# DeltaNet preparation: the chunk inverse built from compact 32x32 blocks, with the last level as a corner

**Profile.** One profiled execution on the slowest core, in us unless ns is written; L12 is line 12 of the kernel. 1 busy time (PEld: TensorE's weight loads), 2 busy tenths in 40 slices (PEclk: granted clock), 3 DMA queues, 4 the chain that ended last, 5 costly groups with the idle time before them and its releaser, 6 DMA issues. The chain is left out here.

```text
span 3133.5 us, 58196 instructions
## 1 busy us (share of the span) xinstructions
PE 2872.8 (92%) x20886; PEld 1412.8 (45%) x20887; DVE 1488.8 (48%) x2869; ACT 834.4 (27%) x1553; POOL 1121.7 (36%) x1028
## 2 busy tenths in 40 slices
PE   7999898989999999999988999989889989877896
PEld 3654566864543333333323654658745323222232
DVE  2442644854544444444436443628645434333345
ACT  2232552122212222222225232541122212212222
POOL 0020565431045555555521020556221544433440
PEclk8999999999999999999989999999999999998998
DMA  6100540023449999899959100410135699999946
GB/s 248 57 25 8 192 151 7 4 89 136 164 145 353 365 363 360 335 395 397 361 184 374 54 31 35 166 37 4 70 112 221 245 417 412 406 411 410 408 174 247
DMA packets 121597, 671.65 MB, mean 214 GB/s; under 512 B 25336, under 2 KB 47224, under 8 KB 79552
## 3 DMA queue, kind: packets, MB, share of 16 engines
q1 hardware_dynamic: 78560, 569.33, 46.6%
q0 software_dynamic: 38528, 84.02, 7.3%
q10 hardware_dynamic: 4320, 15.73, 1.3%
HBM read 619.64 MB, written 84.93 MB: 225 GB/s over the span
## 5 line engine op out<-in xcount | busy, mean ns | idle before, releaser
L2387 PE MATMUL psum<-arena 128*64 x1792 | 816.7, 610 | 67.1 <-DVE arena L2483 67.1
L2389 PE MATMUL psum<-arena 128*64 128x512 f32 x1792 | 816.8, 610 | 0.0
L2350 POOL DMA_INDIRECT arena<-h,arena x456 | 523.4, 1148 | 405.2 <-DVE arena L1649 281.8
L2387 PEld LDWEIGHTS psum<-arena 128*64 128x64 f32 x1792 | 241.7, 140 | 553.1 <-issue 553.1
L2409 PE MATMUL psum<-arena 128*64 x896 | 408.1, 599 | 12.2 <-DVE arena L2490 12.2
L828 PE MATMUL psum<-arena 128*128 128x480 f32 (+3 forms) x1088 | 401.6, 526 | 7.1 <-ACT arena L654 4.3
L2411 PE MATMUL psum<-arena 128*64 128x512 f32 x896 | 408.1, 599 | 0.0
L828 PEld LDWEIGHTS psum<-arena 128*128 128x128 f32 x1088 | 208.0, 194 | 180.3 <-issue 167.9
L2439 ACT ACTIVATE arena<-psum 128x256 f32<-128x256 f32 x112 | 42.9, 383 | 899.0 <-PE psum L2389 899.0
L2409 PEld LDWEIGHTS psum<-arena 128*64 128x64 f32 x896 | 123.8, 138 | 270.8 <-issue 270.8
L2451 ACT COPY arena<-arena 128x2048 f32 x114 | 216.9, 1903 | 104.5 <-DMA arena<-in_w_gu 93.1
(11 more groups left out here) (363 smaller groups left out, 3943.7 us busy)
## 6 DMA issues: line engine op xcount, KB each, us to landing
arena<-in_w_gu SPq DMA_DIRECT2D x130, 2048.0 KB, 12.2
arena<-in_w_dn SPq DMA_DIRECT2D x130, 1024.0 KB, 16.9
arena<-in_ada SPq DMA_DIRECT2D x24, 2048.0 KB, 8.8
arena<-y_routed SPq DMA_DIRECT2D x40, 1024.0 KB, 15.4
arena<-in_w_gdn SPq DMA_DIRECT2D x6, 1536.0 KB, 12.4
arena<-in_w_out SPq DMA_DIRECT2D x2, 4096.0 KB, 14.2
arena<-in_w_tok SPq DMA_DIRECT2D x4, 1920.0 KB, 7.7
arena<-h,arena POOLq DMA_INDIRECT x464
```

The source lines that it names most:

```text
L2350: nc.gpsimd.indirect_dma_start(xg[:, u % 2, b], None, h2_quads, bass.IndirectOffsetOnAxis(ap=idx[:, u, b:b + 1], axis=0), bounds_check=QUA ...
L2387: nc.tensor.matmul(psum[half(0), 2 + r, :], xT[:, r, rows_of(k, 0)], W[:, bass.ds(at + k * 2 * DE, 2 * DE)], start=(k == 0), stop=(k == DK ...
L2389: last = nc.tensor.matmul(psum[half(1), 2 + r, :], xT[:, r, rows_of(k, 1)], late_gu[:, k * 2 * DE:(k + 1) * 2 * DE], start=(k == 0), stop= ...
```

**Timings so far.**

| | before |
|---|---|
| time, median of 3 | 3132.72 us (3129.33 to 3139.34) |
| span of the profiled execution | 3133.5 us |
| TensorE busy | 2872.8 us (92%) |
| VectorE busy | 1488.8 us (48%) |
| GpSimd busy | 1121.7 us (36%) |
| ScalarE busy | 834.4 us (27%) |
| mean granted TensorE clock | 0.968 |
| products of `lower` (L1378), TensorE busy | 99.0 us, 2880 instructions |
| products of `correct` (L1388), TensorE busy | 92.8 us, 2880 instructions |

**Reference program.**

```python
GDN_HEADS = 6; GDN_DK = GDN_DV = 64; GDN_CHUNK = 64      # 512 latent and 256 context tokens, float32
    decay = jnp.exp(jnp.where(incl, gc[..., :, None] - gc[..., None, :], -jnp.inf))
    k_beta = k * beta[..., None]
    lower = jnp.where(strict, jnp.einsum('bhnid,bhnjd->bhnij', k_beta, k) * decay, 0.0)
    rhs = jnp.concatenate([v * beta[..., None], k_beta * jnp.exp(gc)[..., None]], axis=-1)
    sol = lax.linalg.triangular_solve(jnp.eye(C, dtype=f32) + lower, rhs,
                                      left_side=True, lower=True, unit_diagonal=True)
    u, w = sol[..., :dv], sol[..., dv:]
```

**Change tried.** Levels 1 to 4 never mix rows of different 32x32 blocks, so they now work on the 32x32 diagonal blocks alone, kept compactly for both directions in one array of 12 blocks (`Tc`, `Uc`, `X`, `Wc`). Each product is 32x32 by 32x32 in one of four diagonal places of the array; there are twice as many products in a level as before (48 for each tile instead of 24). The VectorE operations of a level handle both directions at once, at 128x384 instead of twice 128x384, and one semaphore stands for both directions. Level 5 has only the off-diagonal 32x32 corner of each 64x64 block to fill: 24 products of 32x32 for each of the two steps, a negating copy on VectorE, and no subtraction. ScalarE gets new copies: it collects the diagonal blocks (`own_blocks`), writes them back into the full 64x64 form (`diagonal`) and writes the corner (`corners`), four copies each, on 32 partitions. GpSimd makes the first level in one pair of operations for both directions, and clears the full array once. `solve` and all the rest stay as they were.

```diff
+    j, n = i[:, None] % QUAD, np.arange(QUAD)[None, :]
+
+    def level(d, v):
+        w = 1 << v
+        return (j // (2 * w) == n // (2 * w)) & ((j // w) % 2 == 1 - d) & ((n // w) % 2 == d)
+
+    parts["first"] = np.concatenate([level(1 - d, 0) for d in range(2)], 1)
+    parts["level"] = np.concatenate([level(d, v) for v in range(1, LAST) for d in range(2)], 1)
+    parts["unit"] = j == n
...
-                X = sbuf(st, "Xl", [P, 4, GW])
-                DT = sbuf(st, "DT", [P, 3, 2, GW])
+                X = sbuf(st, "Xl", [P, 2, CW32])
+                Wc = sbuf(st, "Wc", [P, 2, CW32])
+                Uc = sbuf(st, "Uc", [P, 2, CW32])
+                Tc = sbuf(st, "Tc", [P, 3, CW32])
+                DT = sbuf(st, "DT", [P, 2, 2, GW])
...
+                quad = lambda x: slice(QUAD * x, QUAD * x + QUAD)
+                own = lambda x: slice(QUAD * (x % 2), QUAD * (x % 2) + QUAD)
+                ubank = lambda G, d: 4 + 2 * (G % 2) + d
+                lbank = lambda G: 4 + 2 * (G % 2)
+                piece = lambda d, q, m: slice((GH * d + 3 * q + m) * QUAD, (GH * d + 3 * q + m + 1) * QUAD)
+                corner = lambda q, m: slice((3 * q + m) * QUAD, (3 * q + m + 1) * QUAD)
+                part = lambda q, m, a: slice((3 * q + m) * CHUNK + a * QUAD, (3 * q + m) * CHUNK + (a + 1) * QUAD)
+                by_dir = lambda ap: ap.rearrange("p (d h n) -> p d h n", d=2, n=QUAD)
+                each = lambda ap: ap.rearrange("p (d n) -> p d n", d=2).unsqueeze(2).to_broadcast([P, 2, GH, QUAD])
                 nth = lambda G, v: LAST * (G // 2) + v
+                nth4 = lambda G, v: (LAST - 1) * (G // 2) + v
                 blk = lambda q, m: slice((3 * q + m) * CHUNK, (3 * q + m + 1) * CHUNK)
                 v6 = lambda ap: ap.rearrange("p (b n) -> p b n", n=CHUNK)
-                b6 = lambda ap: ap.unsqueeze(1).to_broadcast([P, GH, CHUNK])
                 two = lambda ap: ap.rearrange("p (q x) -> p q x", q=2)
...
+                        def own_blocks(H):
+                            act.wait_ge(lt_done, 2 * H + 2)
+                            if H >= 2:
+                                act.wait_ge(first_done, H - 1)
+                            for x in range(QUADS):
+                                nc.scalar.copy(by_dir(Wc[quad(x), H % 2]),
+                                               WT[quad(x), H].rearrange("p d (h n) -> p d h n", n=CHUNK)[:, :, :, own(x)]).then_inc(wc_done, 1)
+
+                        def diagonal(G):
+                            act.wait_ge(t_done[G % 2], nth4(G, LAST - 2) + 1)
+                            for x in range(QUADS):
+                                nc.scalar.copy(DT[quad(x), G % 2].rearrange("p d (h n) -> p d h n", n=CHUNK)[:, :, :, own(x)],
+                                               by_dir(Tc[quad(x), G % 3])).then_inc(full_done, 1)
+
+                        def corners(G):
+                            act.wait_ge(t_prod[G % 2], nth(G, LAST - 1) + 1)
+                            for x in range(QUADS):
+                                d = x % 2
+                                nc.scalar.copy(v6(DT[quad(x), G % 2, d])[:, :, own(1 - d)],
+                                               psum[quad(x), lbank(G), 0:GH * QUAD].rearrange("p (h n) -> p h n", n=QUAD)).then_inc(full_done, 1)
+
                         gates(0)
+                        own_blocks(0)
                         take_q(0)
...
                                 gates(G + 1)
+                                own_blocks(G + 1)
                                 take_q(G + 1)
+                            if a == 0 and G:
+                                diagonal(G - 1)
+                            if a == 1 and G:
+                                corners(G - 1)
...
                         def first_level(H):
-                            for d in range(2):
-                                n = 2 * H + d
-                                pool.wait_ge(lt_done, n + 1)
-                                if H >= 3:
-                                    pool.wait_ge(wt_prod, 2 * (H - 3) + d + 1)
-                                lo = (1 - d) * NLEV * CHUNK
-                                nc.gpsimd.tensor_tensor(v6(DT[:, H % 3, d]), v6(WT[:, H, d]), b6(cst("level", lo, lo + CHUNK)), ALU.mult).then_inc(masked, 1)
-                                pool.wait_ge(masked, n + 1)
-                                nc.gpsimd.tensor_tensor(v6(DT[:, H % 3, d]), b6(cst("unit")), v6(DT[:, H % 3, d]), ALU.subtract).then_inc(dt1_done, 1)
+                            pool.wait_ge(wc_done, QUADS * (H + 1))
+                            if H >= 3:
+                                pool.wait_ge(wt_prod, 2 * (H - 3) + 2)
+                            nc.gpsimd.tensor_tensor(by_dir(Tc[:, H % 3]), by_dir(Wc[:, H % 2]), each(cst("first")), ALU.mult).then_inc(masked, 1)
+                            pool.wait_ge(masked, H + 1)
+                            nc.gpsimd.tensor_tensor(Tc[:, H % 3].rearrange("p (b n) -> p b n", n=QUAD), cst("unit").unsqueeze(1).to_broadcast([P, NC, QUAD]),
+                                                    Tc[:, H % 3].rearrange("p (b n) -> p b n", n=QUAD), ALU.subtract).then_inc(first_done, 1)
...
                         def lower(G, v):
+                            pe.wait_ge(turned[G % 2], nth(G, v - 1) + 1)
+                            if v == 1 and G >= 2:
+                                pe.wait_ge(u_copied, 2 * (G - 2) + 1)
                             for d in range(2):
-                                c = chain(G, d)
-                                pe.wait_ge(d_done[c], nth(G, v - 1) + 1)
-                                if v == 1 and G >= 2:
-                                    pe.wait_ge(u_copied, 2 * (G - 2) + d + 1)
                                 for m, q in heads:
-                                    for r in range(2):
-                                        b = blk(q, m)
-                                        last = nc.tensor.matmul(psum[half(r), 4 + c, b], WT[half(r), G, d, b], U[half(r), G, d, b], start=True, stop=True)
-                                last.then_inc(x_prod[c], 1)
+                                    for x in range(QUADS):
+                                        last = nc.tensor.matmul(psum[quad(x), lbank(G), piece(d, q, m)], WT[quad(x), G, d, part(q, m, x % 2)],
+                                                                Uc[quad(x), G % 2, piece(d, q, m)], start=True, stop=True)
+                            last.then_inc(x_prod[G % 2], 1)
 
                         def correct(G, v):
+                            pe.wait_ge(x_done[G % 2], nth(G, v - 1) + 1)
                             for d in range(2):
-                                c = chain(G, d)
-                                pe.wait_ge(x_done[c], nth(G, v - 1) + 1)
                                 for m, q in heads:
-                                    for r in range(2):
-                                        b = blk(q, m)
-                                        last = nc.tensor.matmul(psum[half(r), 4 + c, b], X[half(r), c, b], DT[half(r), G % 3, d, b], start=True, stop=True)
-                                last.then_inc(dt_prod[c], 1)
+                                    for x in range(QUADS):
+                                        last = nc.tensor.matmul(psum[quad(x), lbank(G), piece(d, q, m)], X[quad(x), G % 2, piece(d, q, m)],
+                                                                Tc[quad(x), G % 3, piece(d, q, m)], start=True, stop=True)
+                            last.then_inc(t_prod[G % 2], 1)
+
+                        def lower_corner(G):
+                            pe.wait_ge(turned[G % 2], nth(G, LAST - 1) + 1)
+                            for m, q in heads:
+                                for x in range(QUADS):
+                                    d = x % 2
+                                    last = nc.tensor.matmul(psum[quad(x ^ 1), lbank(G), corner(q, m)], WT[quad(x), G, d, part(q, m, 1 - d)],
+                                                            Uc[quad(x), G % 2, piece(d, q, m)], start=True, stop=True)
+                            last.then_inc(x_prod[G % 2], 1)
+
+                        def correct_corner(G):
+                            pe.wait_ge(x_done[G % 2], nth(G, LAST - 1) + 1)
+                            for m, q in heads:
+                                for x in range(QUADS):
+                                    d = 1 - x % 2
+                                    last = nc.tensor.matmul(psum[quad(x ^ 1), lbank(G), corner(q, m)], X[quad(x), G % 2, corner(q, m)],
+                                                            Tc[quad(x), G % 3, piece(d, q, m)], start=True, stop=True)
+                            last.then_inc(t_prod[G % 2], 1)
 
                         def solve(G):
                             pe.wait_ge(it_done, 2 * min(G + 3, NT))
                             if G:
                                 pe.wait_ge(wt_copied, 2 * G)
```

(92 more changed lines are left out.)

**Effect.** New time over old: 1.0311, so slower.

The kernel after takes 3231.79 us (3229.41 to 3234.99), the one before 3135.01 us beside it: a ratio of 1.0311, with an interval of 1.0293 to 1.0329. It is 97 us slower, where a gain of about 43 us was predicted.

What follows compares the result with a forecast made beforehand. TensorE's array time was taken as the limit: level products fall from about 15 to 10.4 us a tile, 4.6 less, minus 1.0 for gaps, net 3.6; twelve tiles save 43 us, giving 3090 us, range 3060 to 3134.

Steps and rivals of the forecast that it cites:

- Where TensorE sets the pace: Where the change acts, TensorE is the limit: busy 20.00 of 20 us, VectorE under 16; a tile every 21.35 us.
- The time of one instruction: Level products: 12 ns for a 32x32 matmul in four places, estimated between 9 and 17.7; 864 take 10.4 us a tile.
- a floor of issuing: Level products: weight load plus matmul no faster than 17.7 ns, 15.3 us a tile, with new gaps 3144 us; slower 0.08.
- the forecast's own term for the level products: Level products of a tile: 864 x 12 ns = 10.4 us instead of about 15, 4.6 us less.
- VectorE's work falls by half: Five levels of a tile: 13 of 30 VectorE operations stay, plus one smaller one, so VectorE isn't the limit.
- 1 us a tile for gaps at joint semaphores and ScalarE's corner copies: Levels and `solve`: 1.0 of the 4.6 us goes to latency gaps and waiting for corner copies, leaving 3.6 a tile.

**Why the prediction was wrong.**

**The main cause.** TensorE's instructions reach it in blocks of 256 (128 matmuls with their weight loads), and where the array was done with a block early, the next one still began about 3.5 us after it. The change replaced 480 matmul instructions of the level products of a tile by 864; with everything else a tile went from 1276 to about 2044 instructions, from 5 blocks to 8. The 8 blocks came one every 3.70 us and the tile took 29.6 us instead of 21.4; 12 tiles make about the 97 us. A stream of 2048 small matmuls that waited for nothing showed the period by itself: 128 matmuls, a gap, 3.45 to 3.76 us from start to start, 55 us in all, of which the array was busy 29.4. The old kernel with its level products split in two, side by side in the array (2236 instructions a tile instead of 1276, same layout and same waits), took 3255.7 us against 3131.6; of two of its tiles, the one at a granted clock of 0.84 took 32.6 us and the one at 1.00 took 32.8. The new kernel with half its level products left out took 3146.0 us against 3231.8 with all, and 21 of these 3146 us were additional work of the experts, which its wrong results caused.

**Where TensorE sets the pace: right for the old kernel, misleading for the new.** The forecast took the array's time for the limit of the stage, since the array was busy 20.00 of 20 us. The old products ran at 30 ns for a matmul, just above the 27 to 28 ns at which instructions arrived in the stream without waits, so that the second limit lay hidden right under the first. Cheaper products uncovered it at once.

**The time of one instruction: the step that failed.** The forecast took 12 ns for a 32x32 matmul in four places and multiplied by 864. The array did even better, 96 in 1.04 us, 11 ns. But a rate within a burst isn't the rate over a tile: 1022 matmuls in 29.6 us are 29 ns each. The forecast did name a floor of issuing as the strongest way to the other side, but priced it at 17.7 ns, and called that an upper bound; it was read from a burst of 47 weight loads, which is shorter than a block. With 27 ns in the place of 12 the forecast's own term for the level products is 864 x 27 = 23.3 us instead of 15 before the change, 8.3 us more a tile and 100 us in all, where it had 4.6 us less a tile. The tile became 8.3 us longer.

**VectorE's work falls by half: right.** It went from 100 to 54 us in the first layer's stretch, and bought nothing, since it wasn't what TensorE waited for.

**1 us a tile for gaps at joint semaphores and ScalarE's corner copies: right in kind, too small, and not what decided here.** Waits for VectorE were 13 of the 57 idle us in the first layer's stretch, waits for the corner copies 2; 42 were waits for the supply. With half of the level products left out, 5 blocks a tile came one every 4.0 us and a tile took 20 us, 1.2 less than in the old kernel; between 520 and 640 us TensorE waited 12 us for VectorE and 5 for the corner copies, about 3 us a tile. So this term was nearer to 3 us than to 1 where the supply held the kernel back less. In both layers together the preparation was 11 us shorter than the old one; the time of that run doesn't show it because of the experts' additional 21 us.

**The clock.** The forecast had no term for it. It fell to 0.69 in the stretch, in which the array stood idle a third of the time. In the stream without waits the blocks took 1.93 us at a granted clock of 0.50 and 1.27 us at the start, and came every 3.45 to 3.76 us either way. With full-array products put between the steps the clock was 0.91, the blocks still 3.45 us apart and the time 3248.1 us, no better. What the low clock adds to `solve` (whose products are busy for 62 us in all, and were for 36) may be part of the 1.9 us by which a tile exceeds 8 periods of 3.46 us. It can't be the usual reason for such an excess: the old kernel's tile with split products, at a granted clock of 1.00, exceeded its 8.7 periods by 2.6 us. A low clock costs much where the array is the limit: with the old products split by columns the array needed 34.8 us for a tile and was busy throughout, and the tile in which the granted clock fell to 0.50 took 53 us.

**What to carry to other kernels.**

Count instructions as well as array time: before work is cut into smaller matmuls, divide the instructions of the stage (matmuls and weight loads) by 256 and multiply by 3.5 us, and compare that with the stage's present time. The stages here came out 2 to 3 us a tile above this product. Gaps named "issue" that come every 128 matmuls, in the middle of work that waits for nothing, were the sign of this limit; leaving out instructions removed it, a higher clock didn't. A rate read from a burst shorter than a block says nothing of the rate that can be kept up. And where an experiment leaves results wrong, look whether later work depends on the data: here 21 us of the experts' work came in that way.

**What the runs showed of the hardware.**

- Instructions of TensorE arrived as packets of 16 KB, 256 instructions for each by the difference of the two kernels' pages (9216 instructions, 36 packets). In a stream without waits they gave 128 matmuls each 3.45 to 3.76 us, at both levels of the clock. In none of the seven traces did two packets begin less than 3.27 us apart.
- The period isn't the transfer's length: the 16 packets of that stream took 1.9% of 16 engines' 56 us, about 1.1 us each. A packet began 1.0 to 1.2 us after its forerunner's first matmul, and the next block began 1.2 to 1.5 us after the packet's end, so the period is these three one after the other. What the first and the last part go to is open.
- The Trainium skill ("Runtime: NRT & Kernel Launch", section "Instruction fetch mechanics") says that the instruction memory is refilled in blocks of 16 KiB, 256 instructions, while the current one executes, and that the cost of crossing a block is mostly hidden. The traces agree with the size of the block and with the transfer during the current block; they don't agree that it is hidden: with 256 instructions done in 1.27 us, 2.46 us of gap followed.
- In four diagonal 32x32 places a matmul passed every 10 to 11 ns within a block (128 in 1.27 us, 96 in 1.04 us). The Trainium skill ("TensorE: Matmul & The Clock Gate", section "Back-to-back issue gap") gives about 25 ns from start to start as the least for 1 to 64 columns; across different places of the array these runs show less, and only the mean over whole blocks, 27 to 28 ns, comes near it, for another reason.
- Two products of 32 moving columns in a row in the same 64x64 place took 30 ns each, as one of 64 columns did; halving the columns gained nothing there.
- A low clock stayed while the array was busy throughout: in the kernel with the products split by columns TensorE waited 0.4 and 1.7 us between 669 and 675 us, and from 690 to 720 us the granted clock was 0.50, with the array busy 30.00 of the 30 us. A step of 192 matmul instructions took 10.5 us there instead of 5.8.
